# Latent attention probabilities scaled on VectorE and turned by plain transposes

**Profile.** One profiled execution on the slowest core, in us unless ns is written; L12 is line 12 of the kernel. 1 busy time (PEld: TensorE's weight loads), 2 busy tenths in 40 slices (PEclk: granted clock), 3 DMA queues, 4 the chain that ended last, 5 costly groups with the idle time before them and its releaser, 6 DMA issues. The chain is left out here.

```text
span 1045.1 us, 25705 instructions
## 1 busy us (share of the span) xinstructions
PE 930.0 (89%) x11169; PEld 666.6 (64%) x11169; DVE 484.1 (46%) x1361; ACT 283.6 (27%) x658; POOL 61.9 (6%) x91
## 2 busy tenths in 40 slices
PE   6899998877799999979989999897689989996786
PEld 4455566766778875645845566776677977663455
DVE  1362388667742533113556148765874251311135
ACT  3330317443211611110142132743321241111000
POOL 0000000000000030012000000000000002001120
PEclk9899999999999999989999999989999999998899
DMA  9869523422069979999842212232026959999992
GB/s 372 356 158 279 152 98 145 163 85 89 9 271 422 374 249 373 378 359 403 326 178 81 92 75 81 98 147 84 9 87 280 419 193 302 388 376 356 373 417 82
DMA packets 43735, 239.79 MB, mean 229 GB/s; under 512 B 5152, under 2 KB 8352, under 8 KB 20064
## 3 DMA queue, kind: packets, MB, share of 16 engines
q1 hardware_dynamic: 30192, 197.42, 49.0%
q0 software_dynamic: 9584, 34.35, 10.8%
q10 hardware_dynamic: 3840, 6.29, 1.9%
HBM read 211.29 MB, written 26.74 MB: 228 GB/s over the span
## 5 line engine op out<-in xcount | busy, mean ns | idle before, releaser
L1083 PE MATMUL bank<-sb_hT,sb_ring 128*128 128x385 f32 (+1 forms) x640 | 207.0, 492 | 4.4 <-ACT sb_hT L1819 4.4
L1083 PEld LDWEIGHTS bank<-sb_hT,sb_ring 128*128 128x128 f32 (+1 forms) x640 | 115.5, 187 | 90.9 <-issue 10.2
L1819 ACT ACTIVATE sb_u<-bank 128x256 f32<-128x256 f32 (+4 forms) x136 | 58.0, 456 | 238.1 <-PE bank L1083 227.6
L1083 PE MATMUL bank<-sb_arena 64*64 64x64 f32 (+5 forms) x1032 | 95.8, 330 | 9.6 <-DMA sb_arena<-weights 5.3
L1083 PE MATMUL bank<-sb_ring,sb_arena 128*64 128x256 f32 (+4 forms) x672 | 80.2, 368 | 1.4 <-DVE sb_ring L2199 0.7
L1083 PEld LDWEIGHTS bank<-sb_arena 128*64 128x64 f32 (+2 forms) x1032 | 55.5, 142 | 36.8 <-issue 19.7
L2202 DVE SCALAR_TENSOR_TENSOR sb_xT<-bank,sb_mod,sb_xT 128x128 f32<-128x128 f32 x144 | 41.2, 345 | 69.9 <-PE bank L1083 69.6
L1083 PEld LDWEIGHTS bank<-sb_ring,sb_arena 128*64 128x64 f32 (+2 forms) x672 | 56.0, 149 | 23.4 <-issue 14.1
L1083 PE MATMUL bank<-sb_o,sb_ring 128*128 128x257 f32 (+1 forms) x384 | 64.4, 327 | 0.0
L1083 PE MATMUL bank<-sb_u,sb_arena 64*64 64x64 f32 (+2 forms) x744 | 55.9, 314 | 8.5 <-issue 2.5
L1083 PEld LDWEIGHTS bank<-sb_o,sb_ring 128*128 128x128 f32 x384 | 58.0, 190 | 5.9
(11 more groups left out here) (233 smaller groups left out, 1297.3 us busy)
## 6 DMA issues: line engine op xcount, KB each, us to landing
sb_ring<-weights SPq DMA_DIRECT2D x95, 1024.0 KB, 8.2
sb_arena<-weights SPq DMA_DIRECT2D x40, 1024.0 KB, 16.5
sb_u<-weights SPq DMA_DIRECT2D x22, 1024.0 KB, 11.3
sb_hT<-weights SPq DMA_DIRECT2D x10, 1024.0 KB, 17.1
sb_sq<-weights SPq DMA_DIRECT2D x8, 1024.0 KB, 16.2
x_slots<-sb_o POOLq DMA_DIRECT2D x1, 6912.0 KB, 39.6
sb_consts<-weights SPq DMA_DIRECT2D x6, 1024.0 KB, 19.8
sb_sq<-x_slots POOLq DMA_DIRECT2D x18, 256.0 KB, 8.0
```

Of the source, the lines that this page charges most:

```text
L1083: return nc.tensor.matmul(out, lhsT, rhs, start=start, stop=stop, skip_group_check=True)
L1819: return nc.scalar.activation(out, in_, func, **kw)
```

**Timings so far.**

| | before |
|---|---|
| time, median of 3 runs | 1055.91 us (1053.96 to 1058.94) |
| profiled execution, span from first to last instruction | 1045.1 us |
| TensorE matmul busy | 930.0 us, 89% |
| VectorE busy | 484.1 us, 46% |
| ScalarE busy | 283.6 us, 27% |
| mean granted TensorE clock | 0.974 |
| latent probabilities to the first product bank read, layer 0 | about 161 to 196 us of the span |

**Reference program.**

```python
def attend(q, k, v, sink, mask):
    s = jnp.einsum('bqhgd,bjhd->bhgqj', q, k).astype(jnp.float32) * HEAD_DIM ** -0.5
    if mask is not None:
        s = jnp.where(mask, s, -1e30)
    sk = jnp.broadcast_to(sink.astype(jnp.float32)[None, :, :, None, None], s.shape[:-1] + (1,))
    p = jax.nn.softmax(jnp.concatenate([s, sk], -1), axis=-1)[..., :-1]
    return jnp.einsum('bhgqj,bjhd->bqhgd', p.astype(v.dtype), v)
```

**Change tried.** For tiles 1 and 2 VectorE multiplies each head's probabilities by 1/sum in place, and TensorE turns them by transposes in place of products with a diagonal. The context tile keeps the diagonal. Tile 1's scaling comes ahead of tile 2's maxima. Tile 2's scaling comes behind tile 1's copies. Two of tile 1's six copies go to ScalarE. `query_factors` and `first_states` go behind all of the attention's steps. ScalarE's SSD steps go behind its copies of tile 1, and its silus to the end of its attention.

```diff
@@ psum_plan
-                        g("va"[t == 2 and b % 2], "pT", l, t, grp, b)
+                        g("va"[b % 2 if t == 2 else t * grp * b > 0], "pT", l, t, grp, b)
@@ buffers
-        diag = [carve(lent, 8, P) for _ in range(2)]
+        diag = carve(lent, 8, P)
+        lent[1] += 8 * P
@@ TensorE, att_values
-                                last = mm(bank[:, m * P:(m + 1) * P], probs[t % 2][:, h, b * P:(b + 1) * P],
-                                          diag[t % 2][:, h, :])
+                                out, part = bank[:, m * P:(m + 1) * P], probs[t % 2][:, h, b * P:(b + 1) * P]
+                                last = tr(out, part) if t else mm(out, part, diag[:, h, :])
@@ ScalarE, copies
+                    if t == 1:
+                        ssd_steps(l)
                     bank = filled(act, "pv", l, t)
@@ ScalarE, attention
-                        if t == 2:
-                            ssd_steps(l)
-                            act.wait_ge(conv_ready, l + 1)
-                            f(u[:, UX:UDT, 1:W + 1], conv, ACT.Silu).then_inc(silu_ready, 1)
-                            f(u[:, UZ:UZ + 2, 1:W + 1], u[:, UZ:UZ + 2, 1:W + 1], ACT.Silu).then_inc(z_ready, 1)
-                            roots_next()
                     else:
                         copies(t)
                         if t == 0:
                             factors(1)
                         if t:
                             fill(l, f"pv{t}")
+                        if t == 2:
+                            act.wait_ge(conv_ready, l + 1)
+                            f(u[:, UX:UDT, 1:W + 1], conv, ACT.Silu).then_inc(silu_ready, 1)
+                            f(u[:, UZ:UZ + 2, 1:W + 1], u[:, UZ:UZ + 2, 1:W + 1], ACT.Silu).then_inc(z_ready, 1)
+                            roots_next()
@@ VectorE, probabilities
                         if t:
-                            out = diag[t % 2].rearrange("p (g m) n -> p m g n", g=2)[:, i // 2:i // 2 + 2, :, :]
+                            for j in range(4):
+                                g, m = heads_of(t, i + j)
+                                out = probs[t % 2][:, 4 * g + m, :]
+                                last = ts(out, out, total[:, j:j + 1], None, ALU.mult)
                         else:
-                            out = diag[0].rearrange("p (m g) n -> p m g n", g=2)[:, i // 2:i // 2 + 2, :, :]
-                        tt(out, bc(bc(C("ident"), 1, 2), 1, 2), bc(shaped(total, 2, 2), 3, P), ALU.mult)\
-                            .then_inc(probs_ready, 1)
+                            out = diag.rearrange("p (m g) n -> p m g n", g=2)[:, i // 2:i // 2 + 2, :, :]
+                            last = tt(out, bc(bc(C("ident"), 1, 2), 1, 2), bc(shaped(total, 2, 2), 3, P), ALU.mult)
+                        last.then_inc(probs_ready, 1)
@@ VectorE, attention
                     if step == "scores":
+                        if t == 2:
+                            probabilities(1)
                         maxima(t)
                         if t != 1:
                             fill(l, f"sc{t}")
                     else:
-                        if t < 2:
-                            probabilities(t)
+                        if t == 0:
+                            probabilities(0)
+                        copies(t)
                         if t == 1:
                             probabilities(2)
-                        copies(t)
                         if t:
                             fill(l, f"pv{t}")
-                        if t < 2:
-                            query_factors(l, t)
-                        if t == 1:
-                            first_states(l)
+                for d in range(2):
+                    query_factors(l, d)
+                first_states(l)
```

**Outcome.** Change in run time: +0.64%.

| | before | after |
|---|---|---|
| time, median of 20 runs | 1051.76 us (1048.01 to 1060.73) | 1059.86 us (1050.76 to 1065.94) |
| ratio to before | | 1.0064, 95% interval 1.0044 to 1.0084 |
| second measurement, 12 runs beside 23 of before | 1055.92 us | 1057.48 us, ratio 1.0037 (1.0008 to 1.0066) |
| span of the profiled execution | 1045.1 us | 1059.4 us; 1056.0 us in a second profile |
| mean granted TensorE clock | 0.974 | 0.953; 0.961 in the second profile |

The kernel is slower, by 0.4 to 0.6%, or 4 to 7 us. The ratios are the recorded ones, over all runs; the quotients of the medians would be 1.0077 and 1.0015. The two profiled spans lie 14.3 us apart, more than the runs do.

A forecast was written before the change was run, and what follows sets the result against it. The prediction took a hand-over between TensorE and VectorE after the attention to bound the kernel. A gain of 4.7 us less 4.4 us per layer, about 0.6 us in all, gave 1055 us, range 1050 to 1060 us.

The forecast's parts named there:

- The gain on TensorE: Each latent tile's 24 products, 5.6 us, become transposes of about 2.7 us: 2.9 us less per tile, 5.8 us per layer.
- The scaling: On VectorE, sixteen scalings of 384 columns at about 0.41 us each, 6.6 us; second tile's exponentials about 1.3 us later.
- The last modulation transpose: On TensorE, at the attention's end: expected near 188 us where it was 192.74, some 4.7 us earlier.
- way to a slower kernel: Weights or delayed exponentials hold TensorE; transpose gains only 2 us, VectorE's tail stays 4.4 us longer: 1061.5 us; slower by over 0.5%: 0.15.
- wait of 1.14 us: TensorE's wait before the first products, expected to pay for most of the exponentials' delay of about 1.3 us.
- VectorE's tail: Behind the last modulation transpose: four multiplications at 0.88 to 0.95 us and a little under 1 us of states, about 4.4 us.
- The hand-over: VectorE, working straight through, reaches the first product bank at about 196.1 us where it was 196.4.
- The silus: On ScalarE, behind the copies: should still end before the first column copies need ScalarE.
- 4.7 − 4.4 = 0.3 us per layer: Transpose 4.7 us earlier less 4.4 us of factors and states behind it: 0.3 us gained per layer, about 0.6 us in all.

**Why the prediction was wrong.**

The main cause: VectorE's `query_factors` and `first_states`, put behind the last modulation row, take back what the transposes gain and leave TensorE waiting 2.3 us, and TensorE works at half clock (granted 0.50) behind that wait. From the first product bank to the first merge of the RWKV stage the two layers took 38.4 us in place of 32.6, in two profiles of the changed kernel alike. That is 5.8 us of a loss of 4 to 7 us. With these two functions moved into an earlier wait of VectorE, and all the rest of the change kept, the kernel took 0.9979 times the time of before (0.9954 to 1.0005). With these two functions put last in the kernel before, and nothing else, it took 1.0151 times (1.0114 to 1.0189).

- The gain on TensorE was predicted as 2.9 us per tile, with 24 transposes at about 2.7 us where 24 products took 5.6. It was right: 2.84 us.
- The scaling was predicted as 0.41 us per head, and the second latent tile's exponentials as 1.3 us later. Measured: four heads in 1.41 us, one every 0.33 us; these exponentials began 0.5 us later (170.10 in place of 169.58 us). The Trainium skill's page VectorE: DVE Perf Modes, section "The perf-mode tier table (the rule you actually need)", has float32 `tensor_scalar` in SBUF go at twice the rate of `tensor_tensor`. The trace agrees in direction, not in size: 0.33 us from one start to the next for 384 columns, and 0.87 us for 770 columns of `tensor_tensor`.
- The last modulation transpose was to come 4.7 us sooner, near 188 us. It came 3.5 us sooner, at 189.22, and 4.0 us sooner in the second profile, as TensorE stood 1.72 us for modulation weights between the tiles. The prediction had this wait only in its way to a slower kernel. Its own terms, 5.8 us less work and 1.3 us of delay of which a wait of 1.14 us pays most, give 5.6 us; it does not say what the other 0.9 us are.
- VectorE's tail, its work between the last modulation row and the first product bank, was to grow by 4.4 us. That was right: 7.74 us in place of 3.30.
- The hand-over, the moment when VectorE reads the first product bank behind the attention, was predicted near 196.1 us where it had been 196.4. It came at 197.33 us in one profile and 196.82 in the other. From the first score matmuls of the latent tiles it is 43.45 and 42.43 us, where before had 42.39, and 0.2 us more than before in layer 1: nothing gained, up to 1.1 us lost.
- The silus were to be done before ScalarE's first column copy of the next stage. They were, just: the table load behind them ended at 198.56, and the copy at 198.84 us waited 0.28 us for TensorE. Put 14 us sooner, they brought no gain (ratio 1.0046, interval 1.0019 to 1.0073).

The step that failed is the sum "4.7 − 4.4 = 0.3 us per layer". It ended at the product bank, as if all behind it would move by the same time. Its first term measured 3.5 and 4.0 us and its second 4.4, so the sum was already a small loss; but what was missing is the price of the wait, 5.8 us in the two layers; the later hand-over added 1.2 us in one profile and 0.2 us in the other. TensorE was done with its part sooner, VectorE was not, and the time freed on TensorE turned into idle time: 1.72 and 1.74 us for weights and 2.31 us for VectorE in layer 0. The time of 1059.86 us lies inside the range of 1050 to 1060 us, but by luck: before took 1051.76 us beside it, and the forecast was a gain of 0.6 us. The way to a slower kernel that the prediction named, at 1061.5 us, is close to the time and names another cause: a tail and weights that push everything back, with no clock in it. By its own terms, 2 us gained against 4.4 lost in two layers, it comes to 4.8 us and not to 5 to 6; with the 3.5 to 4.0 us that were gained it comes to 0.8 to 1.8 us.

The table puts the traces beside the times. The second column is the time from the first scores of the latent tiles to the first merge, both layers together, as the difference to before. The third is the time at a granted clock of 0.50 between the first product bank and the merge, in layer 0 and in layer 1, each slice of 1 us counted by its clock. The last is the ratio to before turned into us, with its interval.

| kernel | scores to merge | at 0.50 | whole time |
|---|---|---|---|
| before | 117.4 us | 0 and 6.8 us | |
| changed | +7.0 | 13.6 and 10.2 | +6.7 (4.6 to 8.8) |
| changed, second measurement | +6.0 | 10.2 and 13.7 | +3.9 (0.8 to 7.0) |
| changed, ScalarE's silus 14 us sooner | +6.8 | 13.7 and 13.7 | +4.9 (2.0 to 7.7) |
| changed, the wait of 2.3 us filled with matmuls on constants | +0.3 | 0 and 6.8 | +1.7 (−1.5 to 4.9) |
| changed, the two waits for weights filled as well | +0.6 | 0 and 6.8 | +4.4 (1.4 to 7.4) |
| changed, the two functions in the earlier wait | −4.3 | 0 and 3.4 | −2.2 (−4.9 to 0.5) |
| before, the two functions last | +14.8 | 13.7 and 10.2 | +15.9 (12.0 to 19.9) |

Layer 0 is plain: the clock fell to 0.50 in all four profiles with the wait of 2.3 us and in none without it. In layer 1 it fell in every kernel, before among them, so something else brings it on there, which stays open; with the wait it lasted 10 to 14 us, without it 3 to 7. Three matmuls on constants in the wait of 2.3 us alone brought the stretch from the first product bank to the merge from 19.6 back to 15.2 us in layer 0. In the times, the two functions put last in the kernel before say most: their longer tail alone would be 9 us, and the interval starts at 12. The granted clock, averaged over all runs of a kernel, goes the same way: 0.960 for the changed kernel beside 0.965 of before; 0.957 with the two functions last in the kernel before, beside 0.966 of before, and 0.964 to 0.966 in the three kernels without the wait. One row does not fit: with the waits for weights filled as well, the whole time is 1.4 to 7.4 us over before, though the stretch is nearly as short as with the wait of 2.3 us filled alone. As these intervals overlap that of the changed kernel, how much of the whole time the fill gives back isn't settled by the runs; half-clock stretches elsewhere, 50 to 83 us in a profile, blur it.

The transposes are not what the half clock needs: the kernel of before with only the two functions moved doesn't turn its latent probabilities by transposes, and the twelve matmul records of 385 columns behind its wait of 2.33 us took 4.22 us in place of 2.35; the changed kernel with its wait of 2.3 us filled does, and kept the clock at 1.00 in layer 0. The Trainium skill's page TensorE: Matmul & The Clock Gate, section "Part 4: PE-mode transpose", says that the full clock doesn't engage for transposes. A loss of it is not seen here: the granted clock is 1.00 from 172 to 176 us, with nearly all of a tile's transposes in that stretch. The Trainium skill's same page, section "Part 1: The HAM clock gate (the "warmup" mystery)", has the clock at one of two levels, 1.2 and 2.4 GHz, and the traces agree: stretches of 0.50 and 1.00, and values between only where the clock changed within a stretch.

**What to carry to other kernels.**

When work is taken from one engine, follow the time it frees to the next engine in line: if that engine can't start sooner, the gain becomes a wait, and on TensorE a wait can cost more than its length: here one of 2.3 us cost 3.5 to 4.5 us in layer 0. Before work is put at the end of an engine's stage, look for the longest wait inside the stage; here 4.4 us of factors went into one of 4.11 us, and that one move was worth the whole loss. Where the runs of one kernel scatter by 1%, compare a short stretch with the same work in every kernel.

**What the runs showed of the hardware.**

- Behind a wait of 2.3 us TensorE ran at half clock in both layers of every profile that had the wait: eight of eight, in four profiles. The price was 3.5 to 4.5 us in layer 0 and 1.4 to 2.3 us in layer 1, where the four profiles without the wait, before among them, had 3 to 7 us at half clock too.
- A wait of 1.75 us for weights, followed by busy work, was not followed by half clock (layer 0 of the changed kernel with its wait of 2.3 us filled). Shorter waits are no guarantee either: in layer 1 the kernel before fell to 0.50 about 3 us behind a wait of 0.59 us, with TensorE busy between.
- Plain transposes of 128 columns cost half of the float32 products that they replace, both at a granted clock of 1.00: 24 in 2.84 us, where 24 products took 5.60.
